# Order of value products and score products on TensorE inside the attention of a two-layer trunk

**Trace summary.** One profiled execution on the slowest core, in us unless ns is written; L12 is line 12 of the kernel. 1 busy time (PEld: TensorE's weight loads), 2 busy tenths in 40 slices (PEclk: granted clock), 3 DMA queues, 4 the chain that ended last, 5 costly groups with the idle time before them and its releaser, 6 DMA issues.

```text
span 1543.7 us, 23456 instructions; the slowest of 8 cores (1529.9 to 1543.7 us)
## 1 busy us (share of the span) xinstructions
PE 1338.3 (87%) x7794; PEld 676.5 (44%) x7794; DVE 586.3 (38%) x1169; ACT 569.1 (37%) x828; POOL 89.5 (6%) x179
## 2 busy tenths in 40 slices
PE   1648896889899999999994989678899999999995
PEld 1424453445444444444442544344444444444444
DVE  1134783664562222221112477276563111111125
ACT  1436345767472111110023634677654111110112
POOL 3010000000000101100001000000000000000000
PEclk9958997888999999999996999799999999999998
DMA  9370321334144666643213033000022433323214
GB/s 158 123 116 28 69 54 30 63 63 69 28 69 70 115 110 119 108 83 56 43 25 62 28 75 63 15 2 1 1 33 37 69 55 55 51 42 51 38 24 164
DMA packets 34160, 95.15 MB, mean 62 GB/s; under 512 B 7680, under 2 KB 10880, under 8 KB 34048
## 3 DMA queue, kind: packets, MB, share of 16 engines
q0 software_dynamic: 24784, 74.82, 29.5%
q1 hardware_dynamic: 9264, 18.83, 3.7%
HBM read 157.96 MB, written 10.49 MB: 109 GB/s over the span
## 4 chain that ended last, share of the span: by engine, by line
PE 70%; DVE 11%; ACT 6%; issue 6%; DMA 6%; SPq 1%; DVEq 0%; ACTq 0%; POOL 0%; POOLq 0%
PE PS L747 24%; PE PS L774 8%; PE PS L730 5%; PE PS L707 5%; PE PS L428 4%; PE PS L548 4%; PE PS L787 3%; PE PS L800 3%; DMA STG<-xin 3%; PE PS L532 2%; PE PS L456 2%; ACT ARENA L953 2%; DMA RING<-w_in 2%; PE PS L470 2%; PE PS L401 2%
## 5 line engine op out<-in xcount | busy, mean ns | idle before, releaser
L747 PE MATMUL PS<-HY,RING 128*128 128x512 bf16 x1728 | 378.9, 379 | 1.3 <-DVE ARENA L1339 1.3
L747 PEld LDWEIGHTS PS<-HY,RING 128*128 128x128 bf16 x1728 | 167.1, 98 | 202.8 <-issue 6.9
L963 ACT ACTIVATE XB<-PS 128x512 bf16<-128x512 f32 x132 | 70.7, 596 | 370.9 <-PE PS L747 330.4
L953 ACT ACTIVATE ARENA<-PS,NBA 128x1024 bf16<-128x1024 f32 x176 | 187.3, 1114 | 48.0 <-PE PS L533 46.6
L1339 DVE TENSOR_TENSOR ARENA<-PS,XB 128x512 bf16<-128x512 f32 x132 | 84.4, 684 | 226.3 <-PE PS L747 168.5
L840 ACT ACTIVATE SQ<-X 128x512 bf16<-128x512 f32 x120 | 73.0, 627 | 252.1 <-DVE X L1332 251.8
L1332 DVE SCALAR_TENSOR_TENSOR X<-PS,MOD,X 128x512 f32<-128x512 f32 x96 | 72.0, 750 | 219.8 <-PE PS L787 151.4
L548 PE MATMUL PS<-ARENA 128*128 128x129 bf16 x1408 | 131.2, 239 | 16.5 <-DVE TMPF L1296 15.0
L428 PE MATMUL PS<-HY,RING 128*128 128x512 bf16 x576 | 139.2, 395 | 5.7 <-DVE TMPF L1270 2.5
L774 PE MATMUL PS<-ARENA,RING 128*128 128x512 bf16 x576 | 127.9, 379 | 2.3 <-DVE ARENA L1339 2.3
L548 PEld LDWEIGHTS PS<-ARENA 128*128 128x128 bf16 x1408 | 92.1, 106 | 70.5 <-issue 70.0
(11 more groups left out here) (145 smaller groups left out, 1363.0 us busy)
## 6 DMA issues: line engine op xcount, KB each, us to landing
RING<-w_ffn_in POOLq DMA_DIRECT2D x44, 512.0 KB, 5.5
RING<-w_ada POOLq DMA_DIRECT2D x24, 512.0 KB, 5.6
STG<-w_ada POOLq DMA_DIRECT2D x24, 512.0 KB, 6.1
RING<-w_in POOLq DMA_DIRECT2D x18, 512.0 KB, 8.7
RING<-w_ffn_out POOLq DMA_DIRECT2D x16, 512.0 KB, 5.1
STG<-xin SPq DMA_DIRECT2D x12, 512.0 KB, 3.8
yout<-STG SPq DMA_DIRECT2D x12, 512.0 KB, 2.7
RING<-w_out POOLq DMA_DIRECT2D x8, 512.0 KB, 5.3
```

The source lines that it names most:

```text
L747: ins = e.matmul(PS[:, base + t, :], slot[:, k, jj * 128:jj * 128 + 128], HY[:, k, tile(t)], start=(k == 0), stop=(k == 7))
L953: e.activation(out=EB[:, eb:eb + 2, :], in_=PS[:, sbk:sbk + 2, :], func=AF.Exp, scale=0.125, bias=NBA[:, U["nb"]:U["nb"] + 1]).then_inc(*p ...
```

**Starting point.**

| what | value |
|---|---|
| time, median of 3 runs | 1542.51 us (1541.19 to 1543.02) |
| profiled execution: its own time, its span | 1545.27 us, 1543.7 us |
| TensorE (PE) busy | 1338.3 us, 87% of the span |
| VectorE (DVE), ScalarE (ACT) busy | 586.3 us (38%), 569.1 us (37%) |
| chain that ended last | PE 70%, DVE 11%, ACT 6%, issue 6%, DMA 6% |
| exponentials, line 953 | 176, mean 1114 ns, 187.3 us; idle before them 48.0 us, of which 46.6 for scores |
| value products, line 548 | 1408, 131.2 us; idle before them 16.5 us, of which 15.0 for VectorE's copies |
| attention on the clock | about 263 to 407 us (layer 0) and 989 to 1107 us (layer 1) |
| granted TensorE clock, 262-330 and 330-400 us | 0.81, 0.83 |
| granted TensorE clock, 980-1000, then to 1107 us | 0.62, then 0.89 to 1.00 |

**Task.**

```python
s1 = einsum('bqhd,bkhd->bhqk', q1, k1) * scale      # q1, k1: 64 wide
s2 = einsum('bqhd,bkhd->bhqk', q2, k2) * scale      # q2, k2: 64 wide
p  = softmax(s1) - lam * softmax(s2)
y  = einsum('bhqk,bkhe->bqhe', p, v)                # v: 128 wide
y  = rms_norm(y, subln_g[l]) * (1.0 - lam_init)
```

**Change tried.** Value products ahead of the scores two steps on.

Within a step of the loop the two calls trade places. The instructions, their sizes, their buffers and their waits stay as they are; the two score calls ahead of the loop stay too.

```diff
             scores(l, 0)
             scores(l, 1)
             for g in range(len(STEPS)):
+                pv(l, g)
                 if g + 2 < len(STEPS):
                     scores(l, g + 2)
-                pv(l, g)
                 if g == 2:
                     bound_turn(l, 1, 7)
```

**Outcome.** Change in run time: +0.56%.

With the value products first the kernel took 1551.19 us, median, against 1542.51 us: a ratio of 1.0056, 95% interval 1.004 to 1.0071, so about 8.7 us slower (6.2 to 11.0 us by the interval). Executions in which one die ran longer at a lower clock are left out of all times here. Why the two sets of the kernel before differ by 2.8 us was not shown, so the loss is best read as 5 to 9 us.

The account below looks back on a forecast made before the run. The prediction took ScalarE to bound long attention units at full TensorE clock. About 12 us from the bank-pair loop and about 5 us from unit changes made 17 us, so 1559 us, within 1546 to 1575.

Parts of the forecast that it names:

- ScalarE bounds a long unit at full clock, and TensorE has slack: Long attention units: exponentials run back to back 1.025 us apart, while TensorE needs 0.88 us a step.
- The loop grows to 2.36 us for two steps: Loop over a bank pair: 1.80 us before, 2.36 with the products in it, 1.18 a step.
- some 80 of the 176 steps: Steps where ScalarE is kept fed: each loses 0.155 us, about 12 us; TensorE at half clock, modulation or VectorE hold the others.
- A second loss at 22 unit changes: Unit ends: scores now stand behind products waiting for VectorE's copies; 0.2 to 0.3 us each, about 5 us.
- The strongest way to the other side: Unit ends: products finish 0.32 us earlier, VectorE copies earlier; if its chain sets most units, the time is about 1536 us.

Follow-up runs that it names:

- the two sets of the kernel before: Unchanged kernel, executed for the comparison with the changed kernel (median 1542.51 us) and 20 times more for the experiments (median 1545.3 us).

**Why the prediction was right in direction and in the loop, and twice too large in size.**

The main cause of the loss is the loop over a bank pair. Before, an exponential released the scores two steps on at once, and the loop of 1.80 us hid under two exponentials; with the value products put into it, it takes longer than two exponentials, and ScalarE waits 0.23 us in every second step. With the products first at all steps but the first of a unit, so that the scores no longer stood behind the wait for VectorE's copies, the kernel was still 0.37% slower (0.19 to 0.55%), about 5.7 us, where the changed kernel is 5.3 us slower by the same executions of the kernel before (8.7 us by its own comparison). With the products first at the first step of each unit alone it was 0.10% slower (-0.02 to 0.22%), which isn't told from no change. With half of the value products left out two steps in the middle of a late unit took 2.12 us instead of 2.35, so the loop's length follows the products put into it.

The prediction's steps, one by one:

- ScalarE bounds a long unit at full clock, and TensorE has slack: right. Exponentials stood 1.0 us apart, TensorE's work was 0.88 us a step. The Trainium skill asks, in "Perfetto Trace Analysis", section "Matmuls", that independent matmul groups rotate through PSUM banks so that the evacuation of one overlaps the matmuls of the next; the trace agrees that the rotation worked before, and shows that with two pairs the issue order decides whether it still does: 0.2 us of slack in 2.0 were there, and 0.56 us of products were put in.
- The loop grows to 2.36 us for two steps: right, 2.35 us measured.
- "some 80 of the 176 steps" pay 0.155 us each, "about 12 us": near the truth for the attention and too large for the kernel's time. With the products first at all steps but the first of a unit (the loop alone) the median core's attention in the two layers grew by 10.8 us in the profiled execution, and the time by 5.7 (2.9 to 8.5). Not all steps pay alike. A late long unit of layer 1 went from 11.42 to 12.70 us. The pair of units 4 and 5 of layer 1 took 17.55 us against 17.28, because VectorE's work on two finished units, 9.78 us from the first copy to the first rescale, has the same length in either order; the pairs before and behind it took 17.68 and 18.64 us against 17.39 and 17.28. Units 9 and 10 of layer 0 pay 0.8 and 0.95 us where ten steps would pay 1.55; that modulation matmuls hold some of their steps already is likely and was not shown.
- A second loss at 22 unit changes, "about 5 us", added to the first: this is the term that was mis-sized most, for the two losses do not add up. With the products first at the first step of each unit alone the median core's attention grew by 3.7 us and the time by 1.5, not told from nothing. On top of the loop the unit changes made only 0.9 us of attention (11.7 with both, 10.8 by the loop alone), and in a late unit of layer 1 0.5 us (1.8 with both, 1.3 by the loop) where they made 1.0 alone.
- The strongest way to the other side, VectorE's earlier start at a unit's end: it didn't come. With the products first at the last step of a unit alone no pair of a long and a short unit got shorter (17.28 us or more, as before). VectorE's copies stood behind its work on the previous unit's transposes, for which it waited 1.46 us, and began 1.38 us behind those transposes in both orders.
- One thing was left out: the time is that of the slowest core, and a longer attention doesn't reach it in full. The median core's attention grew by 11.7 us, the time by 8.7. In the profiled executions the median core's span grew by 10.4 us and the slowest one's by 5.9: the core that was slowest before had run its attention in layer 0 at a lower granted clock and took 137.2 us for it already, as long as the cores took after (137.5). Over more executions the slowest core stood on average 5.3 us above the median core in 20 of the kernel before and 3.3 us in five of the changed kernel, so this gives back about 2 us. What else lies between the attention and the time stays open.

So of the 17 us that were forecast some 5 were never lost in the attention, and some 3 more didn't reach the time; the first figure rests on one profiled execution of each kernel.

**What to carry to other kernels.**

Where two buffers alternate between two engines, add up the loop of one buffer (the consumer's work, the hop, the producer's work, the hop back) and compare it with two periods of the slower engine; whatever is issued between the release and the refill belongs to that loop, even if it is needed anyway. Issue the refill first and the work that nothing waits for soon after it. Then multiply the excess only by the steps that this loop paces: count them in the trace by the runs without idle time on the slower engine, and leave out stretches that a third engine holds. Do not add up two losses that take the same slack: here they made 1.3 and 1.0 us of a unit each alone, and 1.8 together.

**What the runs showed of the hardware.**

Less work on TensorE came with a lower clock and a longer attention. With half the value products left out at inner steps, in the old order, core 0's granted clock from 1000 to 1080 us was 0.79, against 0.94 before (means of stretches at half and at full clock), and the median core's attention took 119.0 us in layer 1 against 116.4 and 133.2 in layer 0 against 132.3; the mean granted clock of a core over its whole span was 0.909 to 0.925 against 0.929 to 0.945 for the kernel before on the same chip. The Trainium skill says in "TensorE: Matmul & The Clock Gate", section "What's actually happening", that the clock is gated by how busy the array has been recently; this fits these runs, where TensorE was busy for 59.1 of those 80 us against 64.8 before. It doesn't explain the change itself, whose kernel was granted 0.96 on core 0 in that window.
